# Second attention: the convolution's norm ahead of the heads, the mix product inside the head loop

**Profile.** One profiled execution on the slowest core, in us unless ns is written; L12 is line 12 of the kernel. 1 busy time (PEld: TensorE's weight loads), 2 busy tenths in 40 slices (PEclk: granted clock), 3 DMA queues, 4 the chain that ended last, 5 costly groups with the idle time before them and its releaser, 6 DMA issues.

```text
span 550.9 us, 6347 instructions; the slowest of 8 cores (534.9 to 550.9 us)
## 1 busy us (share of the span) xinstructions
PE 495.2 (90%) x2209; PEld 361.0 (66%) x2209; DVE 390.3 (71%) x864; ACT 261.3 (47%) x444; POOL 66.5 (12%) x89
## 2 busy tenths in 40 slices
PE   0269999999989998899999897999999999999895
PEld 0134467888768876666788685744575888888544
DVE  2785388799989976695345745665864767779957
ACT  3131456634155436985232423045682645477552
POOL 2000000039824750000000000001000000000000
PEclk9998899996999999999989989889998989998899
DMA  8994132246221322000292453594073688997500
GB/s 235 339 336 147 59 127 77 77 119 264 77 77 54 120 77 77 0 2 1 80 317 89 170 189 137 205 347 149 13 294 118 232 310 311 331 334 259 224 0 20
DMA packets 13680, 88.08 MB, mean 160 GB/s; under 512 B 1536, under 2 KB 2384, under 8 KB 4816
## 3 DMA queue, kind: packets, MB, share of 16 engines
q1 hardware_dynamic: 12912, 85.73, 44.6%
q0 software_dynamic: 736, 1.93, 1.2%
HBM read 87.40 MB, written 0.26 MB: 159 GB/s over the span
## 4 chain that ended last, share of the span: by engine, by line
PE 67%; DVE 17%; ACT 6%; DMA 5%; issue 2%; SPq 1%; DVEq 0%; ACTq 0%
PE ps L1222 9%; PE ps L1516 9%; PE ps L1223 8%; PE ps L1224 8%; PE ps L1781 7%; DMA A<-in_stream_dram 4%; PE ps L1308 3%; PE ps L1455 3%; PE ps L1748 3%; PE ps L1313 2%; PE ps L1749 2%; DVE A L2298 2%; DMA raw<-in_stream_dram 1%; PE ps L1599 1%; DVE wlo L1857 1%
## 5 line engine op out<-in xcount | busy, mean ns | idle before, releaser
L1222 PE MATMUL ps<-Bh,whi 128*128 128x512 f32 (+1 forms) x184 | 78.0, 424 | 2.0 <-DVE Bl L2235 2.0
L1223 PE MATMUL ps<-Bl,whi 128*128 128x512 f32 (+1 forms) x184 | 74.7, 406 | 0.0
L1224 PE MATMUL ps<-Bh,wlo 128*128 128x512 f32 (+1 forms) x184 | 74.3, 404 | 0.0
L781 ACT ACTIVATE whi<-raw 128x2048 fp32r<-128x2048 f32 (+1 forms) x16 | 29.5, 1846 | 43.1 <-DMA raw<-in_stream_dram 43.1
L1222 PEld LDWEIGHTS ps<-Bh,whi 128*128 128x128 f32 (+1 forms) x184 | 36.1, 196 | 11.4 <-DVE Bl L2235 2.9
L1224 PEld LDWEIGHTS ps<-Bh,wlo 128*128 128x128 f32 (+1 forms) x184 | 36.0, 196 | 8.5
L1223 PEld LDWEIGHTS ps<-Bl,whi 128*128 128x128 f32 (+1 forms) x184 | 36.0, 196 | 8.3 <-issue 1.4
L1857 DVE TENSOR_TENSOR wlo<-raw,whi 128x2048 fp32r<-128x2048 f32 (+1 forms) x12 | 26.1, 2174 | 10.1 <-ACT whi L781 10.0
L1748 PE MATMUL ps<-hit,Ar 128*128 128x256 f32 (+1 forms) x88 | 29.0, 353 | 0.3
L1516 PE MATMUL ps<-A 128*96 128x256 f32 (+2 forms) x92 | 27.0, 452 | 0.0
L1222 PE MATMUL ps<-Ar,whi 128*128 128x512 f32 x64 | 26.1, 407 | 0.0
(11 more groups left out here) (376 smaller groups left out, 1143.6 us busy)
## 6 DMA issues: line engine op xcount, KB each, us to landing
raw<-in_stream_dram SPq DMA_DIRECT2D x19, 1024.0 KB, 6.4
A<-in_stream_dram SPq DMA_DIRECT2D x13, 1024.0 KB, 15.4
A<-in_stream_dram SPq DMA_DIRECT2D x5, 2048.0 KB, 9.6
Rf<-in_stream_dram SPq DMA_DIRECT2D x4, 2048.0 KB, 10.7
Bhf<-in_stream_dram SPq DMA_DIRECT2D x3, 2048.0 KB, 12.1
Blf<-in_stream_dram SPq DMA_DIRECT2D x3, 2048.0 KB, 11.6
rawt<-in_stream_dram SPq DMA_DIRECT2D x3, 2048.0 KB, 10.1
A<-in_gate_dram SPq DMA_DIRECT2D x4, 1024.0 KB, 7.8
```

What stands on the lines that cost most here:

```text
L781: f(whi[:, w % HIS, 0:k * nn], raw[:, ci % RAWS, 0:k * nn], ACT.Copy).then_inc(s_hi, 1)
L1222: mm(dst, wh, xh, start=start, stop=False)
L1223: mm(dst, wh, xl, start=False, stop=False)
L1224: return mm(dst, wl, xh, start=False, stop=stop)
```

**Timings so far.**

- time, median of 2: 552.33 us (550.74 to 553.93)
- the profiled execution: its own time: 552.69 us
- span of its slowest core (core 0): 550.9 us
- spans of the cores: 534.9 to 550.9 us
- busy share PE / DVE / ACT / POOL: 90% / 71% / 47% / 12%
- chain that ended last: PE 67%, DVE 17%, ACT 6%, DMA 5%

**Reference program.**

```python
def hybrid_mixer(...):                      # h = h + rms_norm(hybrid_mixer(rms_norm(h)))
    ...
    attn = causal_mla_attention(q_nope, q_rope, k_nope, k_rope, v)   # 8 heads, 96-wide scores, 64-wide values
    a, gate = jnp.split(conv_in, 2, axis=-1)
    c = a * jax.nn.sigmoid(gate)
    c = causal_depthwise_conv(c, conv_w, conv_b)        # 31 taps, 512 channels
    c = jax.nn.silu(layer_norm(c, conv_ln_g, conv_ln_b))
    return jnp.concatenate([attn, c], axis=-1) @ w_o    # 1024 x 1024
...
    e = rms_norm_2(p[i] @ w_ple_proj[i], g_ple[i])      # the "extra" product
    h = h + jax.nn.sigmoid(h @ w_ple_gate[i]) * e
```

**Patch.** The convolution's taps are worked off earlier, all ahead of the head loop. Its layer norm and SiLU are put before the first exponential. The mix product has banks 3 and 6 to itself (two column groups in one bank): its convolution half (k = 4 to 7) runs in heads 0 to 3, the slices k = 0, 1, 2 of the attention half in heads 4, 6 and 7, and slice 3 behind the last head. Scores use banks 4 and 5 in turn. The extra product goes to banks 6 and 2 and is copied out in heads 0 and 1. The split of the next weights (`thi`, `tlo`) stands behind the head loop as before.

```diff
@@ -1076,7 @@
                 full(act, f"e{i}")
-                f(etok[:, 512 * i:512 * i + 512], ps[0:C, (3, 2)[i], :], ACT.Copy).then_inc(s_e, 1)
+                f(etok[:, 512 * i:512 * i + 512], ps[0:C, (6, 2)[i], :], ACT.Copy).then_inc(s_e, 1)
@@ -1092,6 @@
                 f(mxa[:, pair, :], ps[:, OBANK[pair % 2], 0:C], ACT.Copy).then_inc(s_mx, 1)
+            act.wait_ge(s_lnx, 1)
+            f(csq, cacc, ACT.Square).then_inc(s_lnsq, 1)
+            f(tok[0:C, 10:11], ssw[:, 0:1], ACT.Sqrt)
+            act.wait_ge(s_lnv, 1)
+            f(lnroot, lnvar, ACT.Sqrt).then_inc(s_lnr, 1)
+            f(tok[0:C, 11:12], ssw[:, 0:1], ACT.Silu)
+            act.wait_ge(s_lnc, 1)
+            for j in range(4):
+                f(mxc[:, j, 0:C], cacc[:, j, :], ACT.Silu, scale=col("conv_ln_g_2", j),
+                  bias=col("conv_ln_b_2", j)).then_inc(s_silu, 1)
+            act.wait_ge(s_silu, 4)
+            f(mxc[:, :, C:C + H], mxc[:, :, 0:H], ACT.Copy).then_inc(s_silu, 1)
@@ -1101,34 @@
                     out_pair(h // 2 - 1)
-                if h == 2:
-                    for i in range(2):
-                        extra(i)
+                if h < 2:
+                    extra(h)
                 elif h in (5, 6):
...
-            act.wait_ge(s_lnx, 1)
-            f(csq, cacc, ACT.Square).then_inc(s_lnsq, 1)
-            f(tok[0:C, 10:11], ssw[:, 0:1], ACT.Sqrt)
             evac(7)
-            act.wait_ge(s_lnv, 1)
-            f(lnroot, lnvar, ACT.Sqrt).then_inc(s_lnr, 1)
+            out_pair(3)
             tok_root()
-            f(tok[0:C, 11:12], ssw[:, 0:1], ACT.Silu)
-            out_pair(3)
-            act.wait_ge(s_lnc, 1)
-            for j in range(4):
-                f(mxc[:, j, 0:C], cacc[:, j, :], ACT.Silu, scale=col("conv_ln_g_2", j),
-                  bias=col("conv_ln_b_2", j)).then_inc(s_silu, 1)
-            act.wait_ge(s_silu, 4)
-            f(mxc[:, :, C:C + H], mxc[:, :, 0:H], ACT.Copy).then_inc(s_mx, 1)
-            f(tok[0:C, 7:8], ssw[:, 0:1], ACT.Sqrt)
             thi()
...
                 full(act, f"mix{2 * i + 1}")
-                sum_squares(ps[0:C, 4 + 2 * i:6 + 2 * i, 0:256], 3 + i, junk[1]).then_inc(s_ss, 1)
+                sum_squares(ps[0:C, (3, 6)[i], :], 3 + i, junk[1]).then_inc(s_ss, 1)
             tok_root()
@@ -1632,7 @@
             def extra(i):
-                fill(f"e{i}", by_token(ps[0:C, (3, 2)[i], :], [pTf[:, k, :] for k in range(2)],
+                fill(f"e{i}", by_token(ps[0:C, (6, 2)[i], :], [pTf[:, k, :] for k in range(2)],
                                        [x[:, 512 * i:512 * i + 512] for x in ple], range(2), True, True))
@@ -1646,15 @@
             def scores(h):
-                if h >= 3:
-                    pe.wait_ge(s_msk2, h - 2)
+                if h >= 2:
+                    pe.wait_ge(s_msk2, h - 1)
                 if h < 2:
...
                     pe.wait_ge(s_kt, 2)
-                mm(ps[0:C, 4 + h % 3, :], qT2[:, h, :], Kt[:, h, :], start=True, stop=True).then_inc(s_qk2, 1)
+                mm(ps[0:C, 4 + h % 2, :], qT2[:, h, :], Kt[:, h, :], start=True, stop=True).then_inc(s_qk2, 1)
@@ -1682,13 @@
             pe.wait_ge(s_kr, 1)
+            pe.wait_ge(s_cv, CONV // P)
+            for j in range(4):
+                ins = mm(ps[:, 3, 0:C], mean512, cacc[:, j, :], start=(j == 0), stop=(j == 3))
+            fill("lnm", ins)
             scores(0)
             scores(1)
+            pe.wait_ge(s_lnsq, 1)
+            for j in range(4):
+                ins = mm(ps[:, 3, 0:C], mean512, csq[:, j, :], start=(j == 0), stop=(j == 3))
+            fill("lnv", ins)
             pe.wait_ge(s_p, 16)
+            pe.wait_ge(s_v2b, 2)
             extra(0)
-            pe.wait_ge(s_v2b, 1)
             extra(1)
-            pe.wait_ge(s_v2b, 2)
+            mixer = [mxa[:, k, :] for k in range(4)] + [mxc[:, k, H:H + C] for k in range(4)]
+            wo = []
+            def mix(i, ks, start=False, stop=False):
+                o = 256 * (i % 2)
+                for n, k in enumerate(ks):
+                    ins = mm(ps[0:C, (3, 6)[i // 2], o:o + 256], mixer[k], wo[i][k], start=start and n == 0,
+                             stop=stop and n == len(ks) - 1, skip_group_check=True)
+                return ins
@@ -1698,42 @@
                 turn_probs(h)
-                if h == 5:
-                    pe.wait_ge(s_cv, CONV // P)
-                    pe.wait_ge(s_e, 2)
-                    for j in range(4):
-                        ins = mm(ps[:, 3, 0:C], mean512, cacc[:, j, :], start=(j == 0), stop=(j == 3))
-                    fill("lnm", ins)
-            pe.wait_ge(s_lnsq, 1)
-            for j in range(4):
-                ins = mm(ps[:, 3, 0:C], mean512, csq[:, j, :], start=(j == 0), stop=(j == 3))
-            fill("lnv", ins)
+                if h < 4:
+                    wo.append(mid_weights(cols_of(0, 256)))
+                    pe.wait_ge(s_silu, 5)
+                    if h == 2:
+                        pe.wait_ge(s_e, 1)
+                    mix(h, range(4, 8), start=h % 2 == 0)
+                elif h in (4, 6, 7):
+                    k = {4: 0, 6: 1, 7: 2}[h]
+                    pe.wait_ge(s_mx, k + 1)
+                    for i in range(4):
+                        mix(i, [k])
             values(7)
-            mixer = [mxa[:, k, :] for k in range(4)] + [mxc[:, k, H:H + C] for k in range(4)]
-            pe.wait_ge(s_msk2, 8)
-            pe.wait_ge(s_pc2, 8)
-            wo = []
-            pe.wait_ge(s_mx, 3)
-            for i in range(4):
-                wo.append(mid_weights(cols_of(0, 256)))
-                by_token(ps[0:C, 4 + i, 0:256], mixer, wo[i], range(3), True, False)
             pe.wait_ge(s_mx, 4)
             for i in range(4):
-                by_token(ps[0:C, 4 + i, 0:256], mixer, wo[i], [3], False, False)
-            pe.wait_ge(s_mx, 5)
-            for i in (2, 0, 1, 3):
-                fill(f"mix{i}", by_token(ps[0:C, 4 + i, 0:256], mixer, wo[i], range(4, 8), False, True))
-            def keep_warm(n):
+                fill(f"mix{i}", mix(i, [3], stop=True))
+            def keep_warm(n, at=3):
                 for _ in range(n):
-                    mm(ps[:, 3, :], ident, con[:, 0:512], start=True, stop=True)
-            keep_warm(4)
+                    mm(ps[:, at, :], ident, con[:, 0:512], start=True, stop=True)
+            pe.wait_ge(s_msk2, 8)
+            keep_warm(4, 4)
             for i in range(2):
@@ -1775,6 @@
                 pe.wait_ge(*tail_landed(c))
+                if c == 1:
+                    pe.wait_ge(s_h2, 2)
                 for k in range(KD):
@@ -2327,7 @@
             norm(23, 256, 3)
-            conv(10)
+            conv(33)
             for i in range(2):
@@ -2339,7 @@
             tok_rstd(1).then_inc(s_rst, 1)
-            conv(12)
+            conv(22)
@@ -2354,7 @@
             values_out(1)
-            conv(2)
+            conv(len(taps) - cs[0])
@@ -2370,14 @@
                 v.tensor_copy(Kt[HD:C, h, :], kr[HD:C, :]).then_inc(s_kta, 1)
-            conv(8)
...
                 dve.wait_ge(s_qk2, h + 1)
-                v.tensor_tensor_reduce(out=p2w[h % 3], in0=ps[0:C, 4 + h % 3, :], in1=mask, scale=1.0, scalar=-3e38,
+                v.tensor_tensor_reduce(out=p2w[h % 3], in0=ps[0:C, 4 + h % 2, :], in1=mask, scale=1.0, scalar=-3e38,
                                        op0=ALU.add, op1=ALU.max, accum_out=mxw[:, h:h + 1]).then_inc(s_msk2, 1)
@@ -2387,24 @@
+            full(dve, "lnm")
+            v.tensor_tensor(cacc, cacc, ps[:, 3, 0:C].unsqueeze(1).broadcast_to([P, 4, C]),
+                            ALU.subtract).then_inc(s_lnx, 1)
             dve.wait_ge(s_mask, 16)
             masked2(0)
-            for h in range(8):
-                if h < 7:
-                    masked2(h + 1)
-                normalised2(h)
-                if h < 6:
-                    conv(-((cs[0] - len(taps)) // (6 - h)))
-                if h == 6:
-                    assert cs[0] == len(taps)
-                    full(dve, "lnm")
-                    v.tensor_tensor(cacc, cacc, ps[:, 3, 0:C].unsqueeze(1).broadcast_to([P, 4, C]),
-                                    ALU.subtract).then_inc(s_lnx, 1)
             full(dve, "lnv")
             v.tensor_scalar(lnvar, ps[:, 3, 0:C], EPS, None, ALU.add).then_inc(s_lnv, 1)
-            dve.wait_ge(s_ss, 5)
-            tok_variance(D, 7, 2)
+            masked2(1)
             dve.wait_ge(s_lnr, 1)
@@ -2412,6 @@
             v.tensor_tensor(cacc, cacc, lnr.unsqueeze(1).broadcast_to([P, 4, C]), ALU.mult).then_inc(s_lnc, 1)
+            for h in range(8):
+                if 0 < h < 7:
+                    masked2(h + 1)
+                normalised2(h)
+            dve.wait_ge(s_ss, 5)
+            tok_variance(D, 7, 2)
             tok_rstd(4).then_inc(s_rst, 1)
@@ -2430,9 @@
-                half, pair = slice(512 * i, 512 * i + 512), slice(4 + 2 * i, 6 + 2 * i)
```

(8 more changed lines are left out.)

**Outcome.** New time over old: 1.0164, so slower.

The changed kernel takes 560.37 us (median, 556.78 to 562.85) where the kernel before takes 551.32 us (549.12 to 553.93). The ratio is 1.0164, with a 95% interval of 1.0111 to 1.0218: 9 us more, or 6 to 12. The profiled execution took 557.69 us, its slowest core (core 1) 555.8 us; the cores lie between 543.0 and 555.8 us.

What follows compares the result with a forecast made beforehand. TensorE was taken to set the pace. A 3.8 us wait, net of 1.9 idle time regained, cost some 2 us; the last head's tail added about 2.7; weight waits might absorb 1. Predicted: 555.8 us, between 551.5 and 560.

Steps and rivals of the forecast that it cites:

- both places of the loss: Ahead of the first turned head, some 2 us net of regained idle time; behind the last head, about 2.7 us.
- TensorE sets the pace: Head loop, stretch behind it and mix: TensorE busy 12.11 of 13.20, 5.49 of 6.30 and all of 15.40 us.
- The idle time, 1.9 us: TensorE's idle 1.09 us in the head loop plus 0.81 behind it, regainable less the cost of the layer norm's short matmuls.
- TensorE would stand idle for about 3.8 us ahead of the first turned head: First exponential waits behind the layer norm on ScalarE; TensorE has only 4 to 4.8 us of products meanwhile.
- The first step that failed: Wait ahead of the first turned head: about 3.8 us idle, net of the 1.9 some 2 us later.
- The second step that failed: Behind the last head: ScalarE's and VectorE's formerly hidden work takes 6.2 us against about 3.5 needed, adding about 2.7.
- the term behind the last head: Table load, high part and low part, no longer hidden under the mix, add about 2.7 us before the squares are summed.
- The chain drawn for it: Behind the last head: ScalarE 0.5 + 1.5 + 1.9 us, then VectorE 2.3, before summing the squares: 6.2 us.
- The variance of the mix would move from 421.80 to about 426 us: Behind the last head: the variance that ran at 421.80 comes at about 426 through the two new waits.
- Most of the delay would reach the end: Behind the attention stretch TensorE works on without gaps, so most of the delay was expected to reach the end.
- waits for weights might absorb 1 us: Behind the attention stretch, waits for weights may absorb 1 us of the added delay.

**Why the prediction was wrong.**

The forecast was 555.8 us, between 551.5 and 560: 3.5 us over the 552.33 us then known for the kernel before. The kernel got slower by 9 us (medians 551.32 and 560.37 us). The direction and both places of the loss were right; the size was less than half.

The main cause of the outcome: the change puts two pieces of ScalarE's and VectorE's work on TensorE's path that had been hidden. One is the layer norm's SiLU and the table load for the exponential, ahead of the first head; the other is the extra product's root and the split of the next weights, behind the last head. TensorE idles in both places, and its clock falls behind the idle time. The stretch around the attention, from the first turned (transposed) query to the feed-forward's first gate product, grew from 47.2 to 55.3 us. With the order behind the last head mended alone it took 50.8 us; with the exponentials of the first two heads put ahead of the SiLU, and the mix products one head later, 51.8 us; with both 47.4 us. That is nearly the whole loss: the kernel before took 46.7 to 47.9 us on its eight cores, and on the chip of these runs, with nothing but one score bank fewer, 46.4 us on most. With the one long wait that was left filled with unused matmuls as well, it was 45.7 us. These are times of the stretch; the whole times of these runs scatter too much to confirm them.

- TensorE sets the pace, and moving the mix into the head loop can give back only its idle time: this held. With both orders mended and all the moved mix products still in the loop, the stretch is within 1.0 us of the kernel before; with the last long wait filled it is 0.7 to 1.5 us shorter.
- The idle time, 1.9 us, would all come back: about half of it did. Waits for ScalarE's copies, 0.6 and 0.3 us, were left in the changed loop.
- TensorE would stand idle for about 3.8 us ahead of the first turned head: right, it was 4.0.
- The first step that failed: the price of this wait was taken as its length alone. The clock was full up to the wait and 0.55 on average in the 5.5 us behind it: turning the first head took 0.90 us in place of 0.48, the first four mix products (8 records) 3.41 in place of 1.73, a score 1.22 in place of 0.86. That is 2.5 us, and the run with four unused matmuls in this wait, and five more behind the mix, gave back just 2.5 us of the stretch although each wait ended no sooner. The Trainium skill, page "TensorE: Matmul & The Clock Gate", section "HAM oscillation — how this bites in real kernels", describes this for a long wait for a DMA between groups of matmuls: the array falls to half its rate, and the next group starts cold. The wait of 4.0 us here agrees with that.
- The second step that failed: the term behind the last head was put at 2.7 us, and the mended order gave back 4.5 us. The chain drawn for it was 0.5 + 1.5 + 1.9 us on ScalarE (last copies, table load with root, high part), then 2.3 us for VectorE's low part, 6.2 us in all. In the changed kernel's trace the high part was not what VectorE waited for: it had ended at about 422.7 us and the low part began at 424.38. VectorE's own program was longer: a copy and a gap of 0.3 us, table load and root (1.5 us), five small operations of the extra product's factor behind that root (0.9), the products for the norm (2.6, left out of the sum), then the low part (2.3), together 7.5 us with rounding. The sum followed one engine after the other, not the order of VectorE's program.
- The variance of the mix would move from 421.80 to about 426 us: it stood at 426.66, but that nearness is luck. The two traces are of different cores, and the changed one reached the first turned query 2.6 us sooner; counted from there the variance came about 7.5 us later, not 4.
- Most of the delay would reach the end, and waits for weights might absorb 1 us: nothing was absorbed that the runs show. The time grew by 9 us, the stretch by 8.1, and behind the stretch the first gate products took 1.3 us more, at a lower clock: a third slow place that the sum had not.
- Two score banks in place of three had no term in the sum, rightly as far as was tried: alone, in the kernel before, they left the head loop at 18.6 us against 18.7.

In sum: 4.7 us were forecast for the two places before anything was absorbed. The clock behind the first wait added 2.5, the longer chain behind the last head 1.8, and the idle time that did not come back 0.9, 9.9 us in all. Measured were 8.1 us, or 8.9 against the 46.4 us of the chip of the later runs. Part of the difference of 1 to 2 us may be the mix itself: the forecast priced its 32 products at 15.4 us, which the kernel before took at a granted clock of 0.90, where four of them take 1.73 us in the changed loop at full clock. That makes 13.8 us for all, an estimate from these two numbers; it was not tried apart.

**What to carry to other kernels.**

Where an engine is busy nearly all the time, moving its work about gains at most its idle time (1.9 us here); so look first at what the move uncovers on the engines that were hidden beneath it. Write that chain down in the program order of each engine, because a small operation that waits (here one root behind a table load) holds up everything behind it. And price a new TensorE wait at its length plus the slow microseconds after it, here 2.5 us behind a wait of 4.0 and 1.9 us behind one of 1.8. If the wait can't be removed, fill it with unused matmuls: they gave back 2.5 us in one kernel and 1.7 us in another. And read the clock on all cores before crediting its change to an edit.

**What the runs showed of the hardware.**

- The clock fell from full to the lower level behind a wait of 4.0 us (mean 0.55 over the next 5.5 us) and also behind one of 1.8 us (0.61 and 0.68 over the next 4.6 us).
- Over the first gate products, behind waits of about 0.6, 0.8 and 0.3 us that were the same on all cores of both runs, the clock differed between the cores of one run. With the order behind the last head mended it was 0.57 to 0.60 on seven cores and 1.00 on one; with the first exponentials put ahead of the SiLU as well it was 1.00 on four and 0.57 to 0.60 on four. One core could not have told these two kernels apart. With five or nine unused 512-column matmuls behind the mix in place of four it was full on all eight cores, in the changed kernel (nine) as in the one with both orders mended (five). What decides it with four was not tried.
- A table load of ScalarE took 1.28 us each time, and where its input was ready the next activation began 0.01 to 0.02 us after it (the load ahead of the first exponential ran from 386.42 to 387.71 us, the exponential from 387.72). The Trainium skill, page "ScalarE: Activation LUTs", section "What ACT_TABLE_LOAD costs", gives about 1283 ns for the load and about 1380 ns more for a drain, 2.66 us in all. The load agrees; 1.28 us is what stood in the chain here, with no such drain seen between it and the exponential.
- A 47 us stretch of one kernel came out the same within 0.1 us on all 8 cores while the whole spans of the same run differed by up to 35 us (533.8 to 568.6 us). Where whole times scatter, such a stretch can still decide, but it is not free of the clock: in the kernel before it lay between 46.7 and 47.9 us, with a granted clock over its mix of 0.89 on one core and 0.96 on another.
